# Down projections by a seven-product block algorithm, feed-forwards written out as units

## The edit

Rows (hidden channels) and columns (outputs and tokens) of the down projections are taken in pairs, and each 2 × 2 block product is made of seven products in place of eight. Winograd's form is used: sums of weight blocks (T1 to T4), sums of h blocks (seven "forms" of each pair of h tiles, in place of four blocks), and seven additions or subtractions into the residual, accumulated along a chain (P1, P6, P7 and Q4 share a bank that goes on accumulating; so do Q5 and Q3). The 22 row tiles are 11 pairs, in chunks of 4, 4 and 3; a down step is one chunk by half of the output columns, seven units of 24 (or 18) matmuls. The first chunk comes after 10 up slabs, the others after all 22. Weights come in blocks of at most 512 KB through four raw buffers and are split unit by unit into a ring of four. The loops of the feed-forward are written out on every engine; gate and square work is interleaved with the units by position.

```diff
+CHUNKS = [(0, 4), (4, 4), (8, 3)]
+FORM = {"P1": 0, "P7": 1, "P2": 2, "Q4": 3, "Q5": 4, "P6": 5, "Q3": 6}
+PRODUCTS = ("P1", "P2", "P6", "Q5", "P7", "Q3", "Q4")
+def steps_of(layer):
+    up = lambda a, b: [("up", layer, f, 0) for f in range(a, b)]
+    down = lambda c: [("down", layer, c, half) for half in range(2)]
+    return up(0, 10) + down(0) + up(10, NF) + down(1) + down(2)
+def high_at(n):
...
+    return (n + 4,) if m + 4 < PER_LAYER else ()
+def low_at(n):
...
+    return (n + 3,) if m + 3 < PER_LAYER else ()
+def bank_of(d, name):
+    kind, layer, a, half = DS[d]
+    if kind == "up":
+        return 4 * (a % 2) + {"gate": 0, "u": 2}[name]
+    return {"P2": 2, "Q5": 4, "Q3": 4}.get(name, 6 * (half % 2))
...
 # ScalarE
+            def ffn_step(d, j):
+                kind, layer = DS[d][:2]
+                g = tail_of(d)
+                if g is not None and j == (0 if kind == "up" else 1):
+                    act.wait_ge(conv_done, layer * NF + g + 1)
+                    act.activation(t1[:], t1[:], ACT.Gelu_apprx_tanh).then_inc(gel_done, 1)
+                if g is not None and g % 2 and j == (1 if kind == "up" else 4):
+                    act.wait_ge(hf_sum, HF_SUM + (layer * NF + g + 1) // 2)
+                    act.activation(h_forms(g // 2, 0), fs[:], ACT.Copy).then_inc(h_hi, 1)
+                for n in high_at(FIRST[d] + j):
+                    unit_high(n)
...
 # TensorE
+            def down_unit(d, j, name):
+                kind, layer, c, half = DS[d]
+                n = FIRST[d] + j
+                first, pairs = CHUNKS[c]
+                pe.wait_ge(u_lo, U_LO + n + 1)
+                if name in ("P1", "P2", "Q5"):
+                    pe.wait_ge(ev_dve, EV_DVE + BANKS[d, name])
+                else:
+                    read_before(d, {"P6": "P1", "P7": "P6", "Q3": "Q5", "Q4": "P7"}[name])
+                for ab in range(2):
+                    out = ps[:, bank_of(d, name) + ab, 0:HT]
+                    for i in range(pairs):
+                        if half == 0 and j == 0 and ab == 0:
+                            pe.wait_ge(h_lo, (layer * NF) // 2 + first + i + 1)
+                        w = slice((ab * pairs + i) * P, (ab * pairs + i + 1) * P)
+                        wh, wl = uh[ring_slot(n)][:, w], ul[ring_slot(n)][:, w]
+                        hi, lo = (h_forms(first + i, part)[:, FORM[name], :] for part in range(2))
+                        start = i == 0 and name in ("P1", "P2", "Q5")
+                        pe.matmul(out, wh, hi, start=start, stop=False, skip_group_check=True)
+                        pe.matmul(out, wh, lo, start=False, stop=False, skip_group_check=True)
+                        ins = pe.matmul(out, wl, hi, start=False, stop=(i == pairs - 1), skip_group_check=True)
+                ins.then_inc(unit_mm, 1)
...
 # VectorE
+            def weight_sums(d):
+                e, w = DOWN.index(d), 2 * width(d)
+                dve.wait_ge(blk_in[2], BLK_IN[2] + 16 * LOADS[d, 2])
+                tt(rawb[0][:, 0:w], rawb[0][:, 0:w], rawb[2][:, 0:w], ALU.add).then_inc(t_dve, 1)
+                dve.wait_ge(blk_in[3], BLK_IN[3] + 16 * LOADS[d, 3])
+                dve.wait_ge(t_dve, T_DVE + 2 * e + 1)
+                tt(t2s[:, 0:w], rawb[0][:, 0:w], rawb[3][:, 0:w], ALU.add).then_inc(t_dve, 1)
...
+            def forms_low(layer, p):
+                dve.wait_ge(h_hi, layer * NF // 2 + p + 1)
+                tt(h_forms(p, 1), fs[:], h_forms(p, 0).bitcast(F32), ALU.subtract).then_inc(h_lo, 1)
...
+            def add_product(d, j, name):
+                half = DS[d][3]
+                dve.wait_ge(unit_mm, UNIT_MM + FIRST[d] + j + 1)
...
+                r = res[:, 4 * half + t:4 * half + t + 3:2, h * HT:(h + 1) * HT]
+                dve.wait_ge(ev_dve, EV_DVE + EV[d, name] - 1)
+                tt(r, r, both(bank_of(d, name)), op).then_inc(ev_dve, 1)
...
+            def ffn_step(d, j, name):
...
+                elif g is not None:
+                    if j == 0:
+                        evacuate_up(d - 1)
+                    if j == 2:
+                        gated(d - 1)
+                    if j == 5:
+                        forms_low(layer, g // 2)
+                for n in low_at(FIRST[d] + j):
+                    unit_low(n)
+                if kind == "down":
+                    add_product(d, j, name)
...
 # GpSimd
+            def form_sums(layer, f):
+                pool.wait_ge(h_ready, layer * NF + f + 1)
+                pch.link(pool.tensor_tensor(fs[:, 4, :], fs[:, 1, :], fs[:, 3, :], ALU.subtract))
+                pool.tensor_tensor(fs[:, 1, :], fs[:, 0, :], fs[:, 1, :], ALU.subtract)
+                pch.link(pool.tensor_tensor(fs[:, 5, :], fs[:, 4, :], fs[:, 0, :], ALU.subtract))
+                pool.tensor_tensor(fs[:, 6, :], fs[:, 2, :], fs[:, 5, :], ALU.add).then_inc(hf_sum, 1)
...
+            def ffn_step(d):
+                kind, layer, f, _ = DS[d]
+                g = tail_of(d)
+                if kind == "up":
+                    states_in(layer, f)
+                if g is not None:
+                    states_out(d - 1)
+                if kind == "down":
+                    weight_sum(d, "T3")
+                if g is not None and g % 2:
+                    form_sums(layer, g)
+                if kind == "down":
+                    weight_sum(d, "T4")
```

More of the change, by code:

```diff
@@ new lines, with unit_of, ring_slot, slot_before @@
+UNITS = [(d, name) for d in range(NDS) for name in names_of(d)]
+FIRST = [UNITS.index((d, names_of(d)[0])) for d in range(NDS)]
+PER_LAYER = len(UNITS) // 2
+TURN = FIRST[DS.index(("up", 0, 20, 0))]
+def unit_of(d, name):
+    return FIRST[d] + names_of(d).index(name)
+def ring_slot(n):
+    m = n % PER_LAYER
+    return m % 4 if m < TURN else (m + 2) % 4
+def slot_before(n):
+    earlier = [m for m in range(n - n % PER_LAYER, n) if ring_slot(m) == ring_slot(n)]
+    return earlier[-1] if earlier else None
@@ new lines, in high_at, with evacuations @@
+def high_at(n):
+    m = n % PER_LAYER
+    if TURN - 4 <= m < TURN:
+        return {TURN - 2: (n + 2,), TURN - 1: (n + 2, n + 3, n + 4)}.get(m, ())
+    return (n + 4,) if m + 4 < PER_LAYER else ()
+def low_at(n):
+    m = n % PER_LAYER
+    if TURN - 4 <= m < TURN:
+        return {TURN - 4: (n + 3,), TURN - 2: (n + 2,), TURN - 1: (n + 2, n + 3)}.get(m, ())
+    return (n + 3,) if m + 3 < PER_LAYER else ()
+def evacuations():
+    out, n = {}, 0
+    for d in range(NDS):
+        for name in ("gate", "u") if DS[d][0] == "up" else PRODUCTS:
+            n += 1
+            out[d, name] = n
+    return out
@@ new lines, with banks_free @@
+EV = evacuations()
+def bank_of(d, name):
[3 more added lines that the diff above has]
+    return {"P2": 2, "Q5": 4, "Q3": 4}.get(name, 6 * (half % 2))
+def banks_free():
+    last, out = {}, {}
+    for d in range(NDS):
+        up = DS[d][0] == "up"
+        for name in ("gate", "u") if up else PRODUCTS:
+            b = bank_of(d, name)
+            if up or name in ("P1", "P2", "Q5"):
+                out[d, name] = last.get(b, 0)
+            last[b] = EV[d, name]
+    return out
@@ new lines, with blocks_of, loads, width @@
+BANKS = banks_free()
+def blocks_of(d):
+    return tuple(2 * (DS[d][2] % 2) + i for i in range(2)) if DS[d][0] == "up" else (0, 1, 2, 3)
+def loads():
+    out, n = {}, [0] * 4
+    for d in range(NDS):
+        for b in blocks_of(d):
+            n[b] += 1
+            out[d, b] = n[b]
+    return out
+LOADS = loads()
+DOWN = [d for d in range(NDS) if DS[d][0] == "down"]
+FFN_END = [DS.index(("down", layer, 2, 1)) for layer in range(2)]
+def width(d):
+    return 512 if DS[d][0] == "up" else P * CHUNKS[DS[d][2]][1]
@@ L749, in out_stage @@
                 norm_root(norm)
[L751 to L765, removed]
@@ new lines, in ffn @@
+            def ffn(layer):
+                for d in range(NDS):
+                    if DS[d][1] != layer:
+                        continue
+                    for j in range(len(names_of(d))):
+                        ffn_step(d, j)
+                        if d == FFN_END[layer]:
+                            if j in (0, 1):
+                                down_squares(layer, j, (acc if j == 0 else sq)[:], sq_pair)
+                            if layer == 0 and j in (1, 2, 3, 4):
+                                fill_in_c(j - 1)
+                            if layer == 0 and j == 4:
+                                act.wait_ge(unit_mm, UNIT_MM + unit_of(d, "P7") + 1)
+                                split(S0["in_c"], 0)
+                if layer == 0:
+                    act.wait_ge(acc_done, 3 * 2 + 1)
+                    down_squares(0, 2, sq[:], sq_pair)
+                    for i in (4, 5):
+                        fill_in_c(i)
+                    act.wait_ge(acc_done, 3 * 2 + 2)
+                    down_squares(0, 3, sq[:], sq_pair)
+                    for i in (6, 7):
+                        fill_in_c(i)
```

(92 more changed lines are left out.)

462 lines of the change are left out of this document (261 added, 201 removed).

## What the kernel has to compute

```python
def conv_ffn(hn, buf, w_up, cw, cb, w_down):
    g, u = split_cols(hn @ w_up, (D_FF, D_FF))
    gc, new_buf = causal_dwconv(g, buf, cw, cb)
    return (jax.nn.gelu(gc) * u) @ w_down, new_buf
...
    for layer in range(DEPTH):
        ...                       # mixer A/B in layer 0, mixer C in layer 1: yp = yp + out
        fw = (ffn_w_up[layer], ffn_conv_w[layer], ffn_conv_b[layer], ffn_w_down[layer])
        out, buf = conv_ffn(rmsnorm(yp, norm_ffn[layer]), jnp.zeros((bp, FFN_CONV - 1, D_FF), yp.dtype), *fw)
        yp = yp + out
        ...                       # the same for the sample tokens
```

## The kernel as it stood

| | |
|---|---|
| median of 3 runs | 1292.46 us (1290.75 to 1292.72) |
| the profiled execution's span | 1290.2 us |
| TensorE matmul busy | 1252.8 us (97%), 10118 instructions |
| VectorE busy | 695.4 us (54%) |
| ScalarE busy | 464.6 us (36%) |
| GpSimd busy | 186.6 us (14%) |
| down projection of layer 0, of layer 1 | begin at about 612 us and 1146 us |
| last matmul of the last down projection to the end | from about 1273 us to 1290.2 us |

### Profiler output for the unedited kernel

One profiled execution on the slowest core, in us unless ns is written; L12 is line 12 of the kernel. 1 busy time (PEld: TensorE's weight loads), 2 busy tenths in 40 slices (PEclk: granted clock), 3 DMA queues, 4 the chain that ended last, 5 costly groups with the idle time before them and its releaser, 6 DMA issues.

```text
span 1290.2 us, 24720 instructions
## 1 busy us (share of the span) xinstructions
PE 1252.8 (97%) x10118; PEld 1213.3 (94%) x10122; DVE 695.4 (54%) x1294; ACT 464.6 (36%) x539; POOL 186.6 (14%) x281
## 2 busy tenths in 40 slices
PE   6999998899999999999999999999999999999997
PEld 5979995678999999999999999999999999999996
DVE  5468897776365555555323346547555555542222
ACT  5242336652243334333222244344433334331110
POOL 1001002135221111111001110034111111110000
PEclk9999999999999999999999999999999999999997
DMA  6664312023032222222223231222222222222211
GB/s 222 170 121 139 123 34 80 1 101 99 1 137 98 98 90 75 96 98 90 90 90 102 98 131 66 98 68 82 84 96 98 98 92 74 94 90 91 90 63 66
DMA packets 26595, 120.40 MB, mean 93 GB/s; under 512 B 7880, under 2 KB 9224, under 8 KB 14504
## 3 DMA queue, kind: packets, MB, share of 16 engines
q1 hardware_dynamic: 21784, 107.67, 24.6%
q0 software_dynamic: 2048, 10.54, 2.4%
q10 hardware_dynamic: 2704, 1.35, 0.4%
HBM read 115.94 MB, written 3.61 MB: 93 GB/s over the span
## 4 chain that ended last, share of the span: by engine, by line
PE 91%; DVE 5%; issue 1%; ACT 1%; DMA 0%; DVEq 0%; SPq 0%; ACTq 0%
PE ps L889 22%; PE ps L890 22%; PE ps L892 22%; PE ps L1022 4%; PE ps L1025 3%; PE ps L1023 3%; PE ps L1294 2%; PE ps L971 2%; PE ps L1297 1%; PE ps L1295 1%; PE ps L955 1%; DVE xc L1565 1%; PE ps L936 1%; PE ps L1074 1%; PE ps L1095 1%
## 5 line engine op out<-in xcount | busy, mean ns | idle before, releaser
L889 PE MATMUL ps<-xh,w_h 128*128 128x260 f32 x1664 | 435.9, 283 | 0.1
L890 PE MATMUL ps<-xl,w_h 128*128 128x260 f32 x1664 | 434.5, 283 | 0.0
L892 PE MATMUL ps<-xh,w_l 128*128 128x260 f32 x1664 | 334.3, 282 | 0.0
L889 PEld LDWEIGHTS ps<-xh,w_h 128*128 128x128 f32 x1664 | 313.9, 189 | 0.5 <-DVE ut L2049 0.3
L890 PEld LDWEIGHTS ps<-xl,w_h 128*128 128x128 f32 x1664 | 313.3, 188 | 0.1
L1420 DVE TENSOR_TENSOR w_l<-w_raw,w_h 128x2048 fp32r<-128x2048 f32 (+1 forms) x94 | 213.0, 2266 | 158.4 <-ACT w_h L528 158.3
L892 PEld LDWEIGHTS ps<-xh,w_l 128*128 128x128 f32 x1664 | 256.1, 188 | 0.0
L528 ACT ACTIVATE w_h<-w_raw 128x2048 fp32r<-128x2048 f32 (+1 forms) x50 | 92.3, 1846 | 256.0 <-PE ps L892 209.3
L890 PE MATMUL ps<-hl,w_h 128*128 128x260 f32 x704 | 183.9, 282 | 0.0
L889 PE MATMUL ps<-hh,w_h 128*128 128x260 f32 x704 | 183.5, 282 | 0.0
L892 PE MATMUL ps<-hh,w_l 128*128 128x260 f32 x704 | 141.9, 283 | 0.0
(11 more groups left out here) (330 smaller groups left out, 1557.8 us busy)
## 6 DMA issues: line engine op xcount, KB each, us to landing
w_raw<-in_wstream SPq DMA_DIRECT2D x86, 1024.0 KB, 4.8
w_raw<-in_wstream SPq DMA_DIRECT2D x8, 768.0 KB, 4.1
res<-in_x_t SPq DMA_DIRECT2D x4, 520.0 KB, 7.2
out_y<-yt SPq DMA_DIRECT2D x8, 260.0 KB, 2.2
tab<-bias_by_distance SPq DMA_DIRECT2D x16, 128.0 KB
wor<-in_wstream SPq DMA_DIRECT2D x4, 512.0 KB, 5.7
wm<-in_sgu_w ACTq DMA_DIRECT2D x1, 512.0 KB, 3.5
sb_b<-in_sgu_b ACTq DMA_DIRECT2D x1, 512.0 KB, 4.2
```

The lines of the kernel that those rows point to most:

```text
L889: pe.matmul(out[h], wh, hi[h], start=(first and k == 0), stop=False)
L890: pe.matmul(out[h], wh, lo[h], start=False, stop=False)
L892: ins = pe.matmul(out[h], wl, hi[h], start=False, stop=(last and k == nk - 1))
```

## Forecast, written ahead of the run

The prediction took TensorE as the bound where the change acts: 1292.5 − 31.6 (matmuls saved) + 12 (stalls) = 1272.9, rounded to 1272 us, range 1264 to 1281.

## Timing with the edit

Run time went up by 1.8%.

The changed kernel takes 1314.51 us (median of 4 runs, 1312.28 to 1316.49), the kernel before 1292.03 us beside it: a ratio of 1.0176, 95% interval 1.0164 to 1.0189. It is 22 us slower. It was forecast at 1272 us, 1264 to 1281.

What follows compares the result with a forecast made beforehand.

Steps and rivals of the forecast that it cites:

- What TensorE saves: Down projections: 264 of 2112 matmuls go at 119.7 ns each, saving 31.6 us, all on the path.
- GpSimd's sums beside VectorE's at no cost: Down steps: added elementwise work mostly hidden; GpSimd's weight sums, 2.6 us each, add nothing to VectorE's 15.1 us.
- That fits: Four-pair down step: VectorE's splits, PSUM additions and two weight sums take 15.1 us, within TensorE's 20.1 us.
- the forecast's own 21 us for VectorE: Down step just behind an up projection: evacuation, convolution, gate and form difference add about 6 us to VectorE's 15.1 us.
- The chain through GpSimd's queue: Down steps behind an up projection: second weight sum queues behind form sums; 2 to 4 us stall, 12 us in all.
- Other bank waits, "1 to 2 us": Other bank waits, three-pair steps and the hand-over to the next stage: some 1 to 2 us lost.
- 15 against 12 us: Three-pair down steps: TensorE takes 15 us, VectorE 12 us.
- keeps its form and length: The end behind the last matmul: forecast to stay as it was, with no time added.
- strongest way to a slower time: Hand-overs stall TensorE 0.4 us at 84 units, GpSimd chain doubles: 34 + 24 us, about 1319 us; slower: 0.05.

## Review

### Why the prediction was wrong

**Main cause.** The change put 24 sums of weight blocks (T3 and T4 of each down step) and the sums of h blocks on GpSimd, counted as running beside VectorE's work. The two engines shut each other out of SBUF, and ScalarE's and VectorE's later work stood in order behind the sums. VectorE's additions into the residual came late, TensorE waited 33.3 us for PSUM banks, and its clock fell seven times. With the 24 weight sums moved to VectorE, the engine that was already loaded, the kernel took 1286.0 us in place of 1314.5; with VectorE's work spread, the ends reordered and the sums of h blocks moved too, 1265.6 us. Spare sums on GpSimd that nobody read cost 11.5 us.

**What TensorE saves: right.** The forecast saved 31.6 us for 264 matmuls fewer. Both down projections had 2112 matmuls and now have 1848, at the same 0.12 us wherever TensorE doesn't wait, and in the kernel of 1265.6 us the two took 28.4 us less than before (113.1 and 112.1 us against 126.8 each).

**GpSimd's sums beside VectorE's at no cost: the step that failed.** The forecast said that a four-pair step costs VectorE 15.1 us against TensorE's 20.1 us and "That fits", and put GpSimd's sums beside it by their own length (2.6 us; they take 2.39). But a VectorE instruction that begins beside such a sum ends only after it, where it has two SBUF inputs (a difference took 3.86 us in place of 2.06) or is the `tensor_scalar` of the convolution (2.52 us in place of 0.55). Four groups of its instructions took 27 us longer in the changed kernel than in the one whose GpSimd sums were gone. The loss lay less in the amount of work than in when it was done. Behind an up projection the forecast's own 21 us for VectorE exceed 20.1, but VectorE was idle 51.6 of 268 us in the four down stretches of the changed kernel, and in the kernel of 1265.6 us, which gave it more to do, 13.0 of 184 us in three such stretches, nearly without a wait of TensorE.

**The chain through GpSimd's queue: right in size, and not the main cause.** The forecast gave 12 us for T4 standing behind the form sums. The waits before the products Q3 and Q4 of those four steps were 13.7 us in all. Yet with T4 put ahead of the form sums they went, others grew (33.3 us of waits became 30.6), and the kernel gained 4.5 us, hardly more than the spread of the runs. With the form sums off GpSimd it gained 6 us. So the order of the queue decided at which product TensorE waited more than how long.

**Other bank waits, "1 to 2 us": sized wrong.** They were 19.6 us (33.3 less 13.7). Before the third product (P6) of the steps behind an up projection they were 10.4 us, where the convolution stood still behind T3; with GpSimd's weight sums cut to 8 columns 3.5 us of them were left, which T3 doesn't explain. Before P6 of the step after they were 4.9 us, and 4.3 us in three-pair steps, for which the forecast had 15 against 12 us without GpSimd's share; 3.4 of the 4.3 us fell in the last step of layer 0, where VectorE and GpSimd also prepare the next stage. The forecast's sum doesn't even hold its own 1 to 2 us: it adds 12 alone, and its 1272.9 would round to 1273.

**The clock: left out.** Waits of TensorE in the down projections were followed by seven stretches of 3.41 us at a granted clock of 0.50 (1.2 GHz), in one of which 15 matmuls started where 28 would have. So they cost about half their length, 12 us in all by that estimate. Before the change there were none there.

**The two ends: "keeps its form and length" was wrong.** From the last down matmul of layer 0 to the second slab of the next stage it is 10.4 us in place of 7.1, and from the last down matmul to the end 20.4 in place of 17.2: 6.5 us more, for two tiles of squares more (60 column products in place of 40) and low parts that arrive later. Folding the squares in pairs and reordering VectorE's work there brought 8.2 us, a shorter wait in the last step of layer 0 included.

**The sum.** Against ideal down projections (31.8 us saved) the layers lost 27.2 and 22.1 us, 49.3 together: 33.3 of waits, 12.0 of clock and about 4 that no row accounts for. With 6.5 us at the ends and less the 31.8 that is 24.0 us; the two profiled spans differ by 24.0. The forecast had 12 us for all of it. Its "strongest way to a slower time" gave about 1319 us, near the measured time, but by luck: it had a stall of 0.4 us at each of 84 units and a chain twice as long, 24 us, where the trace has 21 waits and 13.7 us, and it said nothing of VectorE and GpSimd at one memory.

What isn't told apart: how much of the 28.5 us that moving the weight sums brought is from VectorE standing still and how much from waits for sums that GpSimd makes more slowly (2.39 us against 1.22) and in order. Cutting GpSimd's weight sums to 8 columns in the same queue brought 19.3 us, the queue order alone 4.5 us, and they need not add. That shutting out alone costs time is shown by the spare sums.

### What to carry to other kernels

Before elementwise work goes to GpSimd to relieve VectorE, count the two as one engine for every VectorE instruction with two SBUF inputs (and for the float32 `tensor_scalar` seen here): a sum of 1024 columns took 2.39 us on GpSimd and could hold VectorE up for nearly all of it, and took 1.22 us on VectorE. Work that saves matmuls has to be checked against the engine that must empty the banks, with a margin, since each wait of TensorE can also cost clock. When a reordering makes one wait go and the time hardly moves, look for an instruction that takes longer than its shape does elsewhere: a mean that rises while the shape stays is the mark of it.

### What the runs showed of the hardware that was not expected

- VectorE and GpSimd shut each other out for whole instructions: a `tensor_scalar` of 536 float32 columns took 2.52 us in place of 0.55, a `scalar_tensor_tensor` 2.78 in place of 0.78, a difference of 1820 columns 3.86 in place of 2.06, each ending after GpSimd's sum had ended. Additions from PSUM with one SBUF input kept their 0.68 to 0.69 us beside GpSimd.
- The other way a GpSimd sum of 260 columns took 1.61 to 1.77 us in place of 0.74, four in a row, while VectorE went from one instruction to the next, most of them with two SBUF inputs.
- TensorE's granted clock fell to 0.50 (1.2 GHz) for 3.41 us after short waits: after one of 2.93 us at 493.6 us, and again at 510.7 us after one of 2.01 us; but a wait of 2.02 us in layer 1 and one of 2.33 us at the end of layer 0 had no such stretch behind them. The kernel of 1265.6 us, whose down projections waited 0.34 us at most, had none in them.
